# A hybrid mixer and expert block on one core: the first mixer's distances made earlier and read back

## The chip, the cores and the metric

The kernel runs on one core of a Trainium2 chip. The core has five engines with queues of their own: TensorE (PE) for matrix products, VectorE (DVE), ScalarE (ACT), GpSimd (POOL), and SyncE (SP), which here only issues DMAs. They meet through semaphores. The metric is the device time of one execution in microseconds (us).

## The reference, cut to what matters

One block of a language model on 1024 tokens of width 1024, float32: a norm, an input projection, two mixers of four heads each (gated linear attention and a gated delta rule), a router with 32 experts, an embedding gate and a last norm. The change touches the projection and the first mixer. That mixer works on chunks of 64 tokens:

```python
def step(S, inp):
    q_c, k_c, v_c, a_c = inp
    b = jnp.cumsum(a_c, axis=-2)
    diff = b[..., :, None, :] - b[..., None, :, :]
    dec = jnp.exp(jnp.where(causal, diff, -jnp.inf))
    attn = jnp.einsum('bhid,bhjd,bhijd->bhij', q_c, k_c, dec)
    o = einsum(q_c * jnp.exp(b), S) + einsum(attn, v_c)
    S = jnp.exp(b_last) * S + einsum(k_c * jnp.exp(b_last - b), v_c)
    return S, o
```

The running sum `b` differs in every column of the head, so the decay stands inside the sum over `d` and can't be taken out of the product of `q` and `k` at once.

## The kernel before, in words

Tokens and model columns are tiled by 128. The stages follow one another; each ends with a barrier of all engines, and the semaphores of a stage are cleared there.

**Input projection** (`project`). 23 pieces of 128 output columns, each in two halves of 512 tokens (a half is a unit), every unit 24 matmuls of split float32 (high and low parts). For each piece SP loads 512 KB of weights into one of two buffers, ScalarE makes the high part (`split`, L374), VectorE the low part (`split`, L525). The pieces come in a fixed order: two of the mixer's queries, the small one (gate, decays), twelve convolution parts `("qkv", j)`, then values, gates, and the mixer's keys. For each convolution part ScalarE copies the two halves out of PSUM (L477), VectorE runs four taps (L608, L611), then the `split` of the piece three parts on, ScalarE a sigmoid (L416), and VectorE the product into `g.qkvT[:, j, :]` (L617, counted by `silu_done`). After the taps of part 0 VectorE also makes the running sums `g.b` (semaphore `run_sum`). Later parts of VectorE's queue normalise `q` and `k` of the second mixer (reciprocals) and make the gate products. GpSimd only issues the stores of the values (`gv_dram`) and gates (`gates_dram`), in 24 DMAs that start once the values come out (L251).

**First mixer** (`gla`). Inside a chunk the pairs (i, j) are split by level: at level l, blocks of 2m = 2·2^l tokens, with i in the second half and j in the first half of a block. With the block's middle as a reference point the decay is a product of one factor of i and one of j. So per level and per pair of heads `p` there is a step: a distance tile `dist` (second halves: `b` minus the middle, made by VectorE in `q_distance`, L883; first halves: the middle minus `b`, made by GpSimd in `k_distance`, L729), its exponential (ScalarE, L842), the products `Q` (VectorE, `q_level`, L892) and `K` (GpSimd, L742), 32 matmuls of 64x64 on TensorE (L763), and two masked copies of the scores from PSUM into `A` (VectorE, `keep`, L900), one for each head of the pair. There are two diagonal steps without a decay (0 and 1) and twelve level steps (2 to 13). `dist`, `Q` and `K` have two buffers each, PSUM four pairs of banks: the products of step n wait for the matmuls of step n-2, the distances of step n for the products of step n-2. VectorE's queue in the loop is

```python
for n in range(len(STEPS)):
    keep(n)
    if n + 2 < len(STEPS):
        q_level(n + 2)
    if n + 4 < len(STEPS):
        q_distance(n + 4)
    if n + 2 >= len(STEPS):
        last_distance(n + 2 - len(STEPS))
```

Before the first two level steps ScalarE blanks both buffers of `Q` and `K` (L845). `keep_running` (L130) are matmuls whose result nobody reads: seven behind the diagonal steps, some more behind the last step. Then VectorE makes `kd` (L923) and `qe` (L929), TensorE turns the keys (L776) and forms the state updates (L790), which need the values `gv`, VectorE the states (L935). SP loads the 2 MB of `gv` as the first thing in the stage and the gate tiles behind it.

## Time and profile before

| | |
|---|---|
| median of 3 runs | 2462.55 us (2460.3 to 2464.43) |
| profiled execution, own time | 2468.2 us |
| its span in the profile | 2466.4 us |
| mean granted TensorE clock | 0.979 of full |
| busy share: PE, DVE, ACT, POOL | 97%, 47%, 24%, 13% |
| projection, first mixer, second mixer and the rest | 0 to 378 us, 378 to 470, from 470 on |

Times in the profile are microseconds from the start of the span; a busy TensorE is not TensorE at its peak. The granted clock is 1.00 at 2.4 GHz and 0.50 at 1.2 GHz. A timeline merges instructions of one kind that follow one another: start, length, engine, line, operation, tiles written and read, count, and in brackets the idle time before and what ended it.

### The profile page before, as it was taken

To read this page: it belongs to the slowest core of one execution; us is meant where nothing else is said; L and a number is where in the kernel's file an instruction comes from. 1 tells how busy PE (TensorE), PEld (TensorE's weight loads), DVE (VectorE), ACT (ScalarE), POOL (GpSimd) and SP (SyncE) were. 2 spreads that over 40 slices of the span, in tenths; PEclk is the share of its full clock that TensorE was granted. 3 is DMA by queue.
4 is the path that set the end of the run, shared out by engine and by line. 5 is a ranking of instruction groups with operands and counts; after the bars stand their busy time and mean duration, and the time that the engine had idled before them with its cause. 6 is when DMAs were issued, how large, how long until landed. Compare 5 with 4: busy or idle time off the path is not lost. (4 is left out here: it accounts for less than half of the span.)

```text
span 2466.4 us, 48435 instructions
## 1 busy us (share of the span) xinstructions
PE 2384.9 (97%) x19341; PEld 2192.8 (89%) x19342; DVE 1156.5 (47%) x1952; ACT 585.7 (24%) x1222; POOL 329.4 (13%) x347
## 2 busy tenths in 40 slices
PE   8999999989897999999999999999999999999798
PEld 6787787687575999999999999999999999999676
DVE  4666717675445333333433343444434334343485
ACT  4434423553322000101111111111111111111265
POOL 0000116162001000011000100100101000010230
PEclk9999997999997999999999999999999999999999
DMA  4111221000525866677887788898898888888552
GB/s 154 44 43 56 90 61 45 27 3 28 180 78 221 284 222 243 240 258 267 296 289 282 288 313 301 305 323 307 311 329 309 323 308 325 311 312 311 206 204 77
DMA packets 113981, 528.48 MB, mean 214 GB/s; under 512 B 15044, under 2 KB 38808, under 8 KB 64696
## 3 DMA queue, kind: packets, MB, share of 16 engines
q1 hardware_dynamic: 99160, 481.16, 54.8%
q0 software_dynamic: 14688, 45.37, 5.6%
q8 instruction: 106, 1.74, 0.3%
q14 instruction: 27, 0.22, 0.0%
HBM read 485.84 MB, written 40.63 MB: 213 GB/s over the span
## 5 line engine op out<-in xcount | busy, mean ns | idle before, releaser
L1957 PE MATMUL ex_psum<-ex_xT,weight_ring_a 128*128 128x134 f32 (+14 forms) x7168 | 898.3, 287 | 2.2 <-DVE ex_xT L1810 2.1
L1957 PEld LDWEIGHTS ex_psum<-ex_xT,weight_ring_a 128*128 128x128 f32 x7168 | 883.7, 191 | 3.6 <-issue 3.0
L1999 PE MATMUL ex_psum<-ex_hT,weight_ring_b 128*128 128x134 f32 (+14 forms) x4096 | 506.0, 286 | 0.0
L1999 PEld LDWEIGHTS ex_psum<-ex_hT,weight_ring_b 128*128 128x128 f32 x4096 | 503.0, 191 | 0.0
L1796 POOL DMA_INDIRECT ex_rows<-xn_dram,ex_list x164 | 156.7, 955 | 1358.5 <-DVE ex_list L1852 1310.7
L1967 DVE TENSOR_SCALAR ex_gate<-ex_psum,bias_gate_up 128x192 f32<-128x192 f32 x256 | 92.6, 403 | 519.6 <-PE ex_psum L1957 511.3
L1971 DVE TENSOR_SCALAR ex_up<-ex_psum,bias_gate_up 128x192 f32<-128x192 f32 x256 | 94.9, 412 | 391.1 <-PE ex_psum L1957 236.7
L1984 ACT ACTIVATE ex_sig<-ex_gate 128x384 f32<-128x384 f32 x128 | 67.0, 523 | 767.9 <-DVE ex_gate L1967 729.1
L2009 ACT ACTIVATE ex_yT<-ex_psum,bias_down 128x192 f32<-128x192 f32 x256 | 83.3, 437 | 502.1 <-PE ex_psum L1999 502.1
L2262 PE MATMUL project_psum<-n_hi,w_in_hi 128*128 128x512 f32 x464 | 187.2, 403 | 2.9 <-DVE n_lo L520 2.9
L2262 PE MATMUL project_psum<-n_lo,w_in_hi 128*128 128x512 f32 x464 | 182.3, 393 | 0.0
L2262 PE MATMUL project_psum<-n_hi,w_in_lo 128*128 128x512 f32 x464 | 182.0, 392 | 0.0
L1957 PE MATMUL ex_psum<-ex_xT,weight_ring_b 128*128 128x134 f32 (+14 forms) x1024 | 131.6, 286 | 2.1 <-issue 2.1
L1957 PEld LDWEIGHTS ex_psum<-ex_xT,weight_ring_b 128*128 128x128 f32 x1024 | 127.8, 191 | 3.2 <-issue 3.2
L2262 PEld LDWEIGHTS project_psum<-n_hi,w_in_hi 128*128 128x128 f32 x464 | 88.0, 190 | 23.7 <-issue 6.2
L2262 PEld LDWEIGHTS project_psum<-n_lo,w_in_hi 128*128 128x128 f32 x464 | 87.8, 189 | 19.3 <-issue 1.9
L2262 PEld LDWEIGHTS project_psum<-n_hi,w_in_lo 128*128 128x128 f32 x464 | 88.0, 190 | 18.8
L2017 DVE STREAM_TRANSPOSE ex_y<-ex_yT 128x1536 f32<-128x1536 f32 (+1 forms) x33 | 85.9, 2604 | 12.9 <-ACT ex_yT L2009 12.9
L1942 DVE STREAM_TRANSPOSE ex_xT<-ex_rows 128x1536 f32<-128x1536 f32 (+1 forms) x32 | 81.8, 2558 | 6.6 <-DMA ex_rows<-xn_dram,ex_list 6.6
L1979 DVE TENSOR_TENSOR ex_hT<-ex_up,ex_gate 128x384 f32<-128x384 f32 x128 | 71.4, 558 | 4.4
L1975 DVE TENSOR_TENSOR ex_gate<-ex_gate,ex_sig 128x384 f32<-128x384 f32 x128 | 70.6, 551 | 0.0
L1984 ACT ACT_TABLE_LOAD x32 | 41.1, 1283 | 88.4 <-DVE ex_gate L1967 88.4
(358 smaller groups left out, 2490.6 us busy)
## 6 DMA issues: line engine op xcount, KB each, us to landing
weight_ring_a<-in_w_gate_up SPq DMA_DIRECT2D x224, 1024.0 KB, 5.1
weight_ring_b<-in_w_down SPq DMA_DIRECT2D x128, 1024.0 KB, 7.0
weight_ring_b<-in_w_gate_up SPq DMA_DIRECT2D x32, 1024.0 KB, 7.1
y_dram<-ex_y SPq DMA_DIRECT2D x80, 192.0 KB, 6.1
w_in_pieces<-in_w_in SPq DMA_DIRECT2D x29, 512.0 KB, 3.6
y_dram<-ex_y SPq DMA_DIRECT2D x52, 128.0 KB, 5.5
project_work<-in_x SPq DMA_DIRECT2D x8, 512.0 KB, 7.4
gates_dram<-project_work POOLq DMA_DIRECT2D x16, 256.0 KB, 2.9
```

The source lines that it names most:

```text
L1796: pool.indirect_dma_start(out=self.rows[:, b, :], out_offset=None, in_=self.g.xn_dram.rearrange("t (a n) -> (t a) n", a=QUARTERS), in_offs ...
L1942: dve.transpose(self.xT[:, :, 0:n * SQ].rearrange("p j (b s) -> p j b s", s=SQ), self.rows[:, 0:n, :].rearrange("p b (r j) -> p j b r", r= ...
L1957: mm = pe.matmul(self.ps[:, bank, i * CAP:i * CAP + width], w[:, k, i * P:(i + 1) * P], self.xT[:, k, 0:width], start=(k == 0), stop=(k == ...
L1967: dve.tensor_scalar(gate[:, i], self.ps[:, gate_bank, i * CAP:(i + 1) * CAP], bias, 7.0, ALU.add, ALU.min).then_inc(self.gu_kept, 1)
L1971: dve.tensor_scalar(up[:, i], self.ps[:, up_bank, i * CAP:(i + 1) * CAP], bias, -7.0, ALU.add, ALU.max).then_inc(self.gu_kept, 1)
L1975: dve.tensor_tensor(gate, gate, self.sig[:, c % 2], ALU.mult).then_inc(self.act_step, 1)
L1979: dve.tensor_tensor(self.hT[:, 2 * c:2 * c + 2, :], up, gate, ALU.mult).then_inc(self.h_done, 1)
L1984: act.activation(self.sig[:, c % 2], self.gate[:, c % 2], ACT.Sigmoid, scale=1.702).then_inc(self.sig_done, 1)
L1999: mm = pe.matmul(self.ps[:, bank, first:first + width], w[:, i, j], self.hT[:, k, 0:width], start=(k == 0 and j % 2 == 0), stop=(k == KT - ...
L2009: act.activation(self.yT[:, j, :], self.ps[:, bank, first:first + CAP], ACT.Identity, bias=bias).then_inc(self.yT_kept, 1)
L2017: dve.transpose(self.y[:, 0:n, :].rearrange("p b (r j) -> p b j r", r=SQ), self.yT[:, :, 0:n * SQ].rearrange("p j (b s) -> p b j s", s=SQ) ...
L2262: mm = pe.matmul(out, left(k), right(k), start=(k == 0 and n == 0), stop=(k == tiles - 1 and n == 2))
```

## The change

The distances of all twelve level steps are made in the projection, by GpSimd, both halves of a step. It uses the last two parts of `g.qkvT`, which are not written until later, as two buffers, and stores each step (512 KB) to a DRAM tensor. The step n may start when `silu_done` reaches 1 + 3n//4. VectorE waits with the product of part `NQKV - 2` (the eleventh) until all stores are in. In the mixer SP loads the distances into four buffers of `dist`, in order; a load waits for the two products that used the buffer. `gv` and the gates stand behind them in SP's queue. ScalarE's exponentials wait for the loads. `keep` copies both heads of a step in one instruction of 128x1024 and waits for both.

```diff
 (project, GpSimd)
+            pool.wait_ge(run_sum, 2)
+            for n, (level, p) in enumerate(LEVEL_STEPS):
+                pool.wait_ge(silu_done, 1 + 3 * n // 4)
+                at = g.qkvT[:, NQKV - 2 + n % 2, :]
+                if n >= 2:
+                    pool.wait_ge(dist_out[n % 2], 16 * (n // 2))
+                first, second = block_halves(at, level)
+                b_first, b_second = block_halves(g.b[:, p, :], level)
+                middle = block_middle(g.b[:, p, :], level)
+                pool.tensor_tensor(first, middle, b_first, ALU.subtract).then_inc(dist_made, 1)
+                pool.tensor_tensor(second, b_second, middle, ALU.subtract).then_inc(dist_made, 1)
+                pool.wait_ge(dist_made, 2 * n + 2)
+                pool.dma_start(g.dist_dram[n], at).then_inc(dist_out[n % 2], 16)
+            for s in dist_out:
+                pool.wait_ge(s, 16 * len(LEVEL_STEPS) // 2).then_inc(dist_all, 1)
 (project, VectorE)
                 dve.wait_ge(sig_done, j + 1)
+                if j == NQKV - 2:
+                    dve.wait_ge(dist_all, 2)
                 dve.tensor_tensor(g.qkvT[:, j, :], acc[j % 2], sg, ALU.mult).then_inc(silu_done, 1)
+LEVEL_STEPS = [(l, p) for l in range(LEVELS) for p in range(2)]
+def block_halves(ap, level):
+    m = 1 << level
+    v = ap.rearrange("p (a i) -> p a i", i=2 * m)
+    return v[:, :, 0:m], v[:, :, m:2 * m]
+def block_middle(ap, level):
+    m = 1 << level
+    return ap.rearrange("p (a i) -> p a i", i=2 * m)[:, :, m - 1:m].to_broadcast([P, T // (2 * m), m])
 (gla)
+    DISTS = 4
-        dist = sb("gla_dist", [P, 2, T])
+        dist = sb("gla_dist", [P, DISTS, T])
 (gla, SP)
+            for n in range(2, len(STEPS)):
+                if n >= 2 + DISTS:
+                    sp.wait_ge(q_done, n - 1 - DISTS)
+                    sp.wait_ge(k_done, n - 1 - DISTS)
+                sp.dma_start(dist[:, n % DISTS, :], g.dist_dram[n - 2]).then_inc(dist_in[n % DISTS], 16)
             sp.dma_start(g.gv[:], g.gv_dram.rearrange("(t p) d -> p t d", p=P)).then_inc(gv_in, 16)
 (gla, GpSimd)
-            k_distance(2)
             pool.memset(A[:], 0.0).then_inc(zeroed, 1)
-            k_distance(3)
...
-                if n + 2 < len(STEPS):
-                    k_distance(n + 2)
 (gla, ScalarE)
-                act.wait_ge(q_dist, n - 1)
-                act.wait_ge(k_dist, n - 1)
-                act.activation(dist[:, n % 2, :], dist[:, n % 2, :], ACT.Exp, scale=1.0 / 16).then_inc(decay_done, 1)
+                act.wait_ge(dist_in[n % DISTS], 16 * ((n - 2) // DISTS + 1))
+                act.activation(dist[:, n % DISTS, :], dist[:, n % DISTS, :], ACT.Exp, scale=1.0 / 16).then_inc(decay_done, 1)
 (gla, VectorE)
-                for parity in range(2):
-                    dve.wait_ge(score_done, 2 * n + parity + 1)
-                    dve.copy_predicated(A[:, 2 * p + parity], mask.bitcast(I32).unsqueeze(1).to_broadcast([P, NT, C]),
-                                        ps[:, bank_of(n, parity), :].rearrange("p (t c) -> p t c", t=NT)).then_inc(kept, 1)
-            q_distance(2)
-            q_distance(3)
+                dve.wait_ge(score_done, 2 * n + 2)
+                dve.copy_predicated(A[:, 2 * p:2 * p + 2].rearrange("p a t c -> p (a t) c"), mask.bitcast(I32).unsqueeze(1).to_broadcast([P, 2 * NT, C]),
+                                    ps[:, bank_of(n, 0):bank_of(n, 1) + 1, :].rearrange("p a (t c) -> p (a t) c", t=NT)).then_inc(kept, 2)
...
-                if n + 4 < len(STEPS):
-                    q_distance(n + 4)
```

## Rows read from the trace of the kernel before

**Rows 1.** Time by stretch: PE, PEld, DVE, ACT, POOL busy; clock, DMA share, GB/s.
```profile
97.50:207.50 110.00, 110.00 (x495) 91.03 (x494) 78.38 (x74) 39.90 (x55) 0.00 (x0) 1.00 0.16 49
207.50:290.00 82.50, 82.50 (x360) 63.05 (x359) 69.12 (x25) 41.92 (x58) 8.43 (x11) 1.00 0.20 63
387.80:395.60 7.80, 5.59 (x193) 5.29 (x192) 7.73 (x10) 2.63 (x3) 6.54 (x5) 1.00 0.02 6
395.60:426.60 31.00, 29.13 (x576) 27.74 (x576) 29.98 (x36) 8.53 (x10) 25.10 (x18) 0.50 0.01 3
```

**Rows 2.** TensorE's timeline in the first mixer (two records to a matmul).
```profile
387.78 3.70 PE L763 MATMUL gla_psum<-gla_q_level,gla_k_level 64*64 64x64 f32 x128
393.20 1.91 PE L763 MATMUL gla_psum<-gla_q_level,gla_k_level 64*64 64x64 f32 x64 [1.73 <-DVE gla_q_level L892]
396.84 29.87 PE L763 MATMUL gla_psum<-gla_q_level,gla_k_level 64*64 64x64 f32 x576 [1.73 <-DVE gla_q_level L892]
```

**Rows 3.** Instructions on the distance tile: ns least/median/most, first and last start.
```profile
L883 DVE TENSOR_TENSOR gla_dist<-gla_b x12: 691/692/1527, 378.2 to 417.3; 128x512 f32<-128x512 f32 x12
L729 POOL TENSOR_TENSOR gla_dist<-gla_b x12: 1041/1547/1552, 378.3 to 417.3; 128x512 f32<-128x512 f32 x12
L842 ACT ACTIVATE gla_dist<-gla_dist x12: 1043/1057/1062, 381.2 to 419.0; 128x1024 f32<-128x1024 f32 x12
L892 DVE TENSOR_TENSOR gla_q_level<-gqkT,gla_dist x12: 695/1530/1764, 383.3 to 421.8; 128x512 f32<-128x512 f32 x12
L742 POOL TENSOR_TENSOR gla_k_level<-gqkT,gla_dist x12: 1262/1280/1513, 384.3 to 420.8; 128x512 f32<-128x512 f32 x12
```

**Rows 4.** VectorE's timeline: one level step of nine alike.
```profile
397.43 1.34 DVE L900 COPY_PREDICATED gla_scores<-gla_level_masks,gla_psum 128x512 f32<-128x512 int32 x2
398.66 1.53 DVE L892 TENSOR_TENSOR gla_q_level<-gqkT,gla_dist 128x512 f32<-128x512 f32 x1
```

**Rows 5.** GpSimd's timeline: the product of the same step.
```profile
398.38 1.27 POOL L742 TENSOR_TENSOR gla_k_level<-gqkT,gla_dist 128x512 f32<-128x512 f32 x1
```

**Rows 6.** DMA issues, projection (100 to 200 us) and mixer: size, us to landing.
```profile
w_in_pieces<-in_w_in SPq DMA_DIRECT2D x10, 512.0 KB, 3.4
...
gv<-gv_dram SPq DMA_DIRECT2D x1, 2048.0 KB, 9.8
gla_gate_in<-gates_dram SPq DMA_DIRECT2D x2, 256.0 KB, 10.0
```

**Rows 7.** ScalarE's timeline at the start of the mixer.
```profile
379.88 1.28 ACT L842 ACT_TABLE_LOAD   x1 [0.36 <-POOL gla_dist L729]
...
385.93 1.04 ACT L845 ACTIVATE gla_k_level<-constants 128x1024 f32<-128x1024 f32 x1
```

**Rows 8.** GpSimd's timeline in the projection: the first of 24 stores.
```profile
212.42 0.95 POOL L251 DMA_DIRECT2D gv_dram<-project_work  x1 [211.01 <-ACT project_work L426]
```

**Rows 9.** VectorE's timeline: second part's split, products of parts nine and eleven.
```profile
103.30 1.22 DVE L525 TENSOR_TENSOR w_in_lo<-w_in_pieces,w_in_hi 128x1024 fp32r<-128x1024 f32 x1
...
173.58 1.23 DVE L617 TENSOR_TENSOR qkvT<-project_work 128x1024 f32<-128x1024 f32 x1 [1.45 <-ACT project_work L416]
...
196.76 1.23 DVE L617 TENSOR_TENSOR qkvT<-project_work 128x1024 f32<-128x1024 f32 x1 [1.97 <-ACT project_work L416]
```

**Rows 10.** ScalarE's timeline: copies of the two halves of the fifth part.
```profile
116.70 0.59 ACT L477 COPY project_work<-project_psum 128x512 f32<-128x512 f32 x1 [3.82 <-PE project_psum L2262]
...
122.14 0.59 ACT L477 COPY project_work<-project_psum 128x512 f32<-128x512 f32 x1 [3.61 <-PE project_psum L2262]
```

**Rows 11.** TensorE's weight loads: the last two level steps, back to back.
```profile
420.70 5.82 PEld L763 LDWEIGHTS gla_psum<-gla_q_level,gla_k_level 64*64 64x64 f32 x128 [0.28 <-DVE gla_q_level L892]
```

**Rows 12.** VectorE's timeline behind the last step.
```profile
426.76 0.73 DVE L900 COPY_PREDICATED gla_scores<-gla_level_masks,gla_psum 128x512 f32<-128x512 int32 x1 [0.21 <-PE gla_psum L763]
427.39 1.21 DVE L910 TENSOR_TENSOR gla_q_level<-gla_b 128x1024 f32<-128x1024 f32 x1
...
435.86 1.32 DVE L935 SCALAR_TENSOR_TENSOR gla_states<-gla_states,gla_chunk_decay,gla_psum 128x128 f32<-128x128 f32 x4
```

More of the change, by code:

```diff
@@ L687, in gla @@
         rest_zeroed, blanked = sem("rest_zeroed"), sem("level_rows_zeroed")
[L688 removed]
+        masks_done, dist_in = sem("level_masks"), [sem(f"distances_in{i}") for i in range(DISTS)]
         score_done, kept = sem("scores"), sem("scores_kept")
@@ L875, in _ @@
         def _(dve):
-            def q_distance(n):
-                level, p = STEPS[n]
-                if n >= 4:
-                    dve.wait_ge(q_done, n - 3)
-                    dve.wait_ge(k_done, n - 3)
-                dve.tensor_tensor(halves(dist[:, n % 2, :], level)[1], halves(b[:, p, :], level)[1], middle(level, p), ALU.subtract).then_inc(q_dist, 1)
             def q_level(n):
@@ L891, in q_level @@
                     dve.wait_ge(blanked, 2 * (n - 2) + 1)
-                dve.tensor_tensor(halves(Q[:, n % 2, :], level)[1], halves(g.gqkT[:, p, :], level)[1], halves(dist[:, n % 2, :], level)[1],
-                                  ALU.mult).then_inc(q_done, 1)
+                dve.tensor_tensor(block_halves(Q[:, n % 2, :], level)[1], block_halves(g.gqkT[:, p, :], level)[1],
+                                  block_halves(dist[:, n % DISTS, :], level)[1], ALU.mult).then_inc(q_done, 1)
             def keep(n):
```

22 lines of the change are left out of this document (5 added, 17 removed).

## The prediction

> **What bounds the kernel now.** I read the page's busy shares first, then the time cut into stretches, then the waits and timelines inside the two stages that the change touches, then the DMA issues. TensorE is busy for 97% of the span (the table above), so only a stretch in which TensorE waits, or runs at the lower clock, can give time back. The input projection is no such stretch: from 97.5 to 207.5 us, and on to 290, TensorE is busy for the whole of the time [rows 1]. There VectorE has slack: 110.0 - 78.4 = 31.6 us idle in the first of these stretches and 82.5 - 69.1 = 13.4 in the second. GpSimd does nothing in the first.
>
> The first mixer's level steps are the stretch that can give. Between 387.8 and 395.6 us TensorE is busy 5.59 of 7.80 us at the full clock (2.4 GHz); from 395.6 to 426.6 it is busy 29.13 of 31.0 us, and the granted clock is 0.50, so 1.2 GHz [rows 1]. The timeline shows what TensorE did ahead of the fall: two steps back to back, 1.73 us idle, one step of 1.91 us, 1.73 us idle [rows 2]. VectorE was busy 29.98 of the 31.0 us [rows 1]: each wait of TensorE ends with VectorE's `q_level` [rows 2].
>
> Why is that product late? One step on VectorE is a distance, two masked copies and `q_level`; the product alone takes 0.695 us, but 1.53 in the median [rows 3]. In one step GpSimd's product starts at 398.38 and ends at 399.65; VectorE's starts at 398.66 and ends at 400.19, 0.54 us after GpSimd's [rows 4, 5]. So VectorE stood until GpSimd was done. GpSimd was late because it also makes half of the distance: 1.04 us at the least, 1.55 in the median [rows 3], and ScalarE's exponential needs both halves. Nine steps at 1.2 GHz started 3.41 us apart.
>
> **The change, part by part.**
>
> *Distances leave the mixer.* Twelve 0.69 us instructions leave VectorE and twelve of 1.55 leave GpSimd [rows 3]. The loop that remains is: step done, masked copy, `q_level` (beside GpSimd's product), step after next. The merged copy is not in the trace. Two single ones back to back take 1.34 [rows 4], which bounds it above, and one takes 0.73 [rows 12], which bounds it below; I take 1.26, which is 0.73 plus the 0.52, rounded up, by which a 1024-column VectorE subtraction (1.21) exceeds a 512-column one (0.69) [rows 3, 12]. VectorE then needs 1.26 + 0.69 = 1.95 us a step, with the wake-ups 2.0. GpSimd needs 1.28, ScalarE 1.06 [rows 3], TensorE 1.85 at the full clock (half of 3.70, [rows 2]). So 2.0 us a step, set by VectorE, if the clock stays up; bounds 1.85 (TensorE) and 2.65 (loads, below).
>
> *The start of the mixer.* The first exponential no longer waits for two subtractions but for a load. A lone 512 KB load landed 3.4 us after issue [rows 6]. SP issues at 378.2, so the data is there at 381.6 and ScalarE's table load starts at 381.7 instead of 379.88 [rows 7]: all that ScalarE does up to the second blanking of `K` comes 1.8 us later, its end at 386.97 + 1.8 = 388.8. The first `K` product moves from 384.3 to 386.1 and ends at 387.6, still under the seven `keep_running` matmuls, behind which step 2 starts at 387.78 [rows 2]; so it starts as before. `K` of step 3 runs 388.85 to 390.4 (1.51, the longest, [rows 3]), step 3 from 390.4 to 392.2. `K` of step 4 follows until 391.9, `q_level` 0.55 behind it, step 4 starts at 392.5. `K` of step 5 starts with step 3 done at 392.3 and ends at 393.8, `q_level` at 394.35, step 5 starts at 394.4. Eight more at 2.0 bring step 13 to 410.4 and its end to 412.25. Before it ended at 426.5. TensorE's idle pieces ahead of these steps are 0.75, 0.3 and then under 0.2 us, against 1.73 each time before, so I take the clock as staying at 2.4 GHz.
>
> *The ring of four loads.* A load for step n+4 goes out once both products of step n are done; 3.4 for landing, 1.06 for the exponential and wake-ups make 4.7, and GpSimd wants it when step n+2 ends, 5.85 later. So it hides, with 1.1 us to spare. If landing took 7.4, a full turn (7.4 + 1.06 + 1.27 + 0.55 + wake-ups) would be 10.6, or 2.65 a step.
>
> *Values loaded last.* 2 MB take 9.8 us to land, the two gate tiles 10.0 [rows 6]. They queue on SP behind the last distance, whose wait ends with step 9's products at about 402.4; they are in at about 414. The first state update, at 434.4 before, comes at about 421. Nothing, with 7 us of cover.
>
> *The tail.* Before, VectorE starts the second `last_distance` at 427.39, 0.89 us after the last step; products and `qe` follow until the first state at 435.86 [rows 12]. Now the copy of step 12 starts at 410.35, then a `last_distance` (1.2) and the merged last copy (1.26): the second `last_distance` starts at 414.0. Everything behind it moves with it: 427.4 - 414.0 = 13.4 us. (That is 14.25 on TensorE less 0.85 lost on VectorE.)
>
> *GpSimd in the projection.* 24 subtractions and 12 stores of 512 KB. VectorE's taps have two inputs in SBUF, like `q_level`; beside a GpSimd product `q_level` lost 1.53 - 0.695 = 0.84 [rows 3]. 24 of these are 20 us against 31.6 idle. Taken at the longest GpSimd distance, 1.55 each, and 0.95 for each issue [rows 8], it would be 48.6. I take the low end, as the row nearest in kind. The tight place is the start, where VectorE runs without a gap: four subtractions during the second part delay the split that ends at 104.5 [rows 9] by 4.2 at 1.04 each. TensorE wants that weight part, for the fifth convolution part, at 111.2: the copy of its first half starts at 116.70, when the unit ends, and a unit takes 5.44 [rows 10]. It holds by 2.5, and later parts by more. So nothing; with the cover gone it is one for one.
>
> The Trainium skill (SBUF — State Buffer, Who interferes with whom) says that the pair VectorE and GpSimd share is an exclusive lock: who starts first holds it for the whole instruction and the other blocks. [Rows 4, 5] agree: VectorE ended 0.54 us after GpSimd did. By that rule a tap that meets a subtraction pays the rest of it, 1.04 to 1.55, which makes 25 to 37 us against 31.6.
>
> *The new wait on VectorE* stands ahead of the eleventh part's product; behind it queue the next part's taps and the weight splits that TensorE needs. The last pair may start at 174.8, when the ninth product is done [rows 9]. Twice (1.04 + 1.3 for a tap in between), 0.95 for the issue and 3.4 for landing make 183.9; the product starts at 196.76. Hidden by 12.9. GpSimd's own queue next holds the values' stores, the first at 212.4 [rows 8]; free too.
>
> **Sum.** Projection 0, mixer -13.4. The profiled execution took 2468.2 us, of which 2466.4 span; it becomes 2454.8 and 2453.0. It lies 5.65 above the runs' median of 2462.55, so the median becomes **2449.1**.
>
> **Rivals.**
>
> *The clock falls all the same.* The start has TensorE idle 0.75 us between steps 2 and 3, and a late load adds to it. At 1.2 GHz two steps back to back took 5.82 us, 2.91 each [rows 11]; VectorE's 2.0 hides under that. Steps 4 to 13 then end at 392.5 + 29.1 = 421.6, 4.9 earlier, less 0.5 for the merged last copy: 4.4, time 2458.2. For it: TensorE was busy 94% for 31 us and stayed at 1.2 GHz, so once down it stays. Against: before, the clock outlasted one idle piece of 1.73 us and fell only after the second [rows 2]; now the pieces are 0.75 and 0.3. The Trainium skill (TensorE: Matmul & The Clock Gate, What's actually happening) has sustained activity release the throttle; [rows 1] show 31 us of it that did not.
>
> *The queued loads land together.* The gate tiles, an eighth of the size, landed 10.0 us after issue, behind the 2 MB [rows 6], which speaks for order in the queue and against this. If the first distance lands with the fourth, at worst 9.8 after issue, the start moves 6.4 further: 13.4 - 6.4 = 7.0, so 2455.6; if the clock falls with it, twelve steps at 2.91 from 392.4 end at 427.3, so 2464.
>
> *GpSimd takes too much from VectorE in the projection* (the other side). Place: the weight splits, which TensorE would wait for. VectorE's idle of 31.6 + 13.4 is used up first; to undo 13.4 and lose 4.9 more, the 24 subtractions must cost 63.3, or 2.64 us each. At 3 us each: 72 - 45 = 27 lost, 13.4 won, time 2476. Rows give 0.84 to 1.55, so it is unlikely; at 2 us each it merely eats 3 of the gain.
>
> **Chances.** Forecast 0.67; clock falls 0.16; loads together 0.07; projection 0.10. The forecast alone spans 2446 to 2453 (1.85 or 2.3 us a step, and the 2 us by which the runs scatter). For eight in ten I go to the second case: **2445 to 2460**. What a measurement of this kernel can tell from no change is about 0.2%, 4.9 us, so faster begins at 2457.6: faster 0.67 + 0.06 (part of the clock's case) = 0.73; same 0.10 + 0.07 (the rest of it, and the loads together) = 0.17; slower 0.10.
>
> **What would show it.** Granted clock 1.00 from 388 to 412; steps 2.0 us apart; `q_level` near 0.7 us; first exponential's table load at 381.7; first state at 422.5; TensorE still busy throughout 97 to 290 us with taps lengthened here and there. I am wrong if the clock reads 0.50 in the level steps, if a load is what the exponentials wait for beyond the first, or if TensorE waits in the projection for a weight split.

## The result, and the profile after

The changed kernel takes 2457.73 us (median of 14 runs, 2452.95 to 2462.24) against 2462.18 for the kernel before beside it (14 runs): by the medians it is 4.45 us faster, by the ratio of the runs, 0.9979 with a 95% interval of [0.9971, 0.9987], 5.2 us. Forecast were 13.4. The time lies in the range, near its upper end; the single time that was named missed by 8.6 us. The profiled execution took 2457.5 us, its span 2455.8.

The two spans differ by 10.6 us, which must not be read as the gain. Of that, 2.5 come ahead of the first mixer, which starts anywhere between 374.9 and 378.2 us in the traces of the kernels below, and 5.3 in the experts (1559.5 and 1554.2 us from their first tile to that of the final stage), where nothing was changed. So the stages are compared from the mixer's own start, ScalarE's first mask copy: 378.2 us before, 375.67 after. From there the first state update begins at +57.67 before and +53.38 after, the second mixer at +94.57 and +90.58. These 4.0 to 4.3 us are near what the runs show.

Time by stretch, after (columns as in [rows 1], which has the same stretches but the third):

```profile
97.50:207.50 110.00, 110.00 (x491) 91.16 (x491) 93.01 (x73) 39.63 (x55) 42.52 (x36) 1.00 0.31 110
207.50:290.00 82.50, 82.50 (x360) 63.03 (x359) 70.89 (x26) 41.91 (x58) 9.05 (x12) 1.00 0.22 68
378.20:387.80 9.60, 9.60 (x53) 5.07 (x48) 3.55 (x4) 8.81 (x10) 3.02 (x2) 0.66 0.64 229
387.80:395.60 7.80, 7.03 (x218) 6.04 (x218) 4.91 (x5) 1.09 (x2) 4.27 (x3) 0.96 0.39 128
395.60:426.60 31.00, 31.00 (x584) 27.61 (x580) 24.06 (x25) 12.33 (x15) 13.08 (x10) 0.57 0.52 172
```

In the projection TensorE is busy for the whole of both stretches, as in [rows 1]; VectorE has 14.6 us more in the first and still 17 idle. In the mixer VectorE is no longer full, DMA engines that moved 3 GB/s now move 172, and the granted clock is 0.66 where the stage starts and 0.57 over the last 31 us. TensorE's timeline (start, length, count, and in brackets the idle time before):

```profile
375.69 4.25 PE L780 MATMUL gla_psum<-gqkT 64*64 64x64 f32 x128 [1.75 <-PEq L116]
379.88 8.70 PE L130 MATMUL gla_psum<-constants 128*128 128x512 f32 x14
388.51 3.43 PE L780 MATMUL gla_psum<-gla_q_level,gla_k_level 64*64 64x64 f32 x128
392.70 26.54 PE L780 MATMUL gla_psum<-gla_q_level,gla_k_level 64*64 64x64 f32 x640 [0.76 <-DVE gla_q_level L900]
419.16 4.40 PE L130 MATMUL gla_psum<-constants 128*128 128x512 f32 x6
```

Against [rows 2]: two idle pieces of 1.73 us have become one of 0.76, and behind it ten steps run without a gap. The record of the clock is 1.2 GHz from 378.0 to 384.8 and from 395.0 to 422.3. VectorE, then GpSimd (the split of [rows 9]; one step; the second `last_distance`; the first states of [rows 12]):

```profile
105.51 1.21 DVE L542 TENSOR_TENSOR w_in_lo<-w_in_pieces,w_in_hi 128x1024 fp32r<-128x1024 f32 x1
...
400.44 1.34 DVE L907 COPY_PREDICATED gla_scores<-gla_level_masks,gla_psum 128x1024 f32<-128x1024 int32 x1 [0.79 <-PE gla_psum L780]
401.68 0.67 DVE L900 TENSOR_TENSOR gla_q_level<-gqkT,gla_dist 128x512 f32<-128x512 f32 x1
...
420.57 1.22 DVE L915 TENSOR_TENSOR gla_q_level<-gla_b 128x1024 f32<-128x1024 f32 x1
...
429.05 2.73 DVE L938 SCALAR_TENSOR_TENSOR gla_states<-gla_states,gla_chunk_decay,gla_psum 128x128 f32<-128x128 f32 x8
```

```profile
400.48 1.28 POOL L761 TENSOR_TENSOR gla_k_level<-gqkT,gla_dist 128x512 f32<-128x512 f32 x1 [1.42 <-PE gla_psum L780]
```

VectorE and GpSimd now wait for TensorE in each step, where TensorE waited for VectorE before. `q_level` takes 0.67 us, its length alone: it starts at 401.68, 0.08 us before GpSimd's product ends (400.48 + 1.28 = 401.76). The merged copy takes 1.34 us, what the two single ones took in [rows 4]. ScalarE at the start, and the loads:

```profile
377.02 1.28 ACT L858 ACT_TABLE_LOAD   x1
378.90 1.06 ACT L858 ACTIVATE gla_dist<-gla_dist 128x1024 f32<-128x1024 f32 x1 [0.60 <-DMA gla_dist<-distances_dram]
```

```profile
gla_dist<-distances_dram SPq DMA_DIRECT2D x12, 512.0 KB, 4.3
gv<-gv_dram SPq DMA_DIRECT2D x1, 2048.0 KB, 11.5
```

The table is loaded while ScalarE still waits for the first distance, so that load delays nothing. A queued distance lands 4.3 us after issue, a lone weight piece 3.4 [rows 6]; the values 11.5 against 9.8.

### The profile page after: what moved, and what is told of

It reads as the page before. It is cut to its first block and busy times, and to the rows that moved or that the text cites. A ratio compares the mean times of both kernels' runs of the same rounds, so it can differ in the third digit from the quotient of the medians.

```text
span 2455.8 us, 48449 instructions
## 1 busy us (share of the span) xinstructions
PE 2379.8 (97%) x19341; PEld 2189.9 (89%) x19342; DVE 1155.8 (47%) x1926; ACT 585.3 (24%) x1222; POOL 355.4 (14%) x371
## 3 DMA queue, kind: packets, MB, share of 16 engines
q1 hardware_dynamic: 100888, 487.45, 56.2%
## 5 line engine op out<-in xcount | busy, mean ns | idle before, releaser
L2265 PEld LDWEIGHTS project_psum<-n_hi,w_in_lo 128*128 128x128 f32 x464 | 87.1, 188 | 18.5
L2020 DVE STREAM_TRANSPOSE ex_y<-ex_yT 128x1536 f32<-128x1536 f32 (+1 forms) x33 | 85.9, 2603 | 12.9 <-ACT ex_yT L2012 12.9
```

The costliest lines, as they stand in the source:

```text
L2020: dve.transpose(self.y[:, 0:n, :].rearrange("p b (r j) -> p b j r", r=SQ), self.yT[:, :, 0:n * SQ].rearrange("p j (b s) -> p b j s", s=SQ) ...
L2265: mm = pe.matmul(out, left(k), right(k), start=(k == 0 and n == 0), stop=(k == tiles - 1 and n == 2))
```

## The experiments

Each kernel is the changed kernel with the edit shown, unless said otherwise; each was timed beside the kernel before. The stage's times come from each kernel's profile, in us from its first mask copy: start of step 2 (the first level step), end of the last step, first state, first instruction of the second mixer. The last column says when the clock was 1.2 GHz, also from there. A ratio stands for all runs of a kernel, the stage's times for one execution, and the two need not agree: order_filled and start_order start the second mixer within 0.3 us of each other, and their ratios are 0.9980 and 0.9966.

| kernel | ratio to before [95%] | step 2 | last step ends | first state | second mixer | clock low |
|---|---|---|---|---|---|---|
| before | 1 | 9.6 | 48.5 | 57.7 | 94.6 | 17.4 to 51.6 |
| changed | 0.9979 [0.9971, 0.9987] | 12.8 | 43.6 | 53.4 | 90.6 | 2.3 to 9.1, 19.3 to 46.6 |
| projection_only | 1.0002 [0.9993, 1.0011] | 9.6 | 48.2 | 57.4 | 94.1 | 17.3 to 51.4 |
| values_first | 1.0000 [0.9991, 1.0009] | 15.8 | 49.1 | 59.0 | 95.7 | 13.0 to 54.0 |
| fill_256 | 0.9981 [0.9971, 0.9991] | 9.6 | 39.1 | 48.9 | 88.2 | 50.1 to 57.0 |
| fill_128 | 0.9984 [0.9972, 0.9995] | 12.8 | 42.9 | 52.7 | 89.6 | 2.3 to 9.1, 39.8 to 46.6 |
| fill_shaped | 0.9992 [0.9982, 1.0003] | 14.3 | 44.2 | 54.0 | 90.7 | 0.4 to 10.6, 41.4 to 48.2 |
| before_filled | 1.0041 [1.0027, 1.0055] | 9.6 | 56.2 | 65.5 | 102.3 | 20.1 to 61.1 |
| start_order | 0.9966 [0.9954, 0.9978] | 8.3 | 40.4 | 50.2 | 87.4 | 16.2 to 43.5 |
| order_filled | 0.9980 [0.9967, 0.9992] | 8.3 | 40.5 | 50.3 | 87.1 | 37.5 to 44.4 |
| two_copies | 0.9971 [0.9961, 0.9981] | 14.4 | 45.3 | 54.5 | 91.4 | 0.6 to 10.8, 21.1 to 48.4 |
| fill_first | 0.9975 [0.9966, 0.9985] | 8.3 | 42.7 | 52.6 | 89.3 | 27.1 to 47.6 |
| three_buffers | 0.9980 [0.9970, 0.9990] | 8.0 | 43.0 | 52.8 | 89.6 | 13.5 to 47.6 |
| three_and_six | 0.9978 [0.9969, 0.9988] | 8.0 | 43.0 | 52.8 | 89.5 | 12.9 to 47.0 |
| fill_parts | 0.9960 [0.9948, 0.9972] | 8.3 | 38.6 | 48.4 | 85.6 | 27.6 to 41.2 |
| start_parts | 0.9961 [0.9947, 0.9975] | 8.3 | 40.4 | 50.3 | 87.0 | 17.5 to 44.8 |
| three_parts | 0.9972 [0.9961, 0.9982] | 8.1 | 40.9 | 50.7 | 87.5 | 14.2 to 44.9 |
| copies_parts | 0.9961 [0.9948, 0.9974] | 8.1 | 39.1 | 48.7 | 85.5 | 20.7 to 44.6 |

**Is the projection free?** The kernel before, with the twelve distances also made and stored in the projection, and never read.

```diff
 (kernel before, project: GpSimd, VectorE)
+            for n, (level, p) in enumerate(LEVEL_STEPS):
...
+                if j == NQKV - 2:
+                    dve.wait_ge(dist_all, 2)
```

> The kernel before with only the projection's part of the change: GpSimd makes and stores the distances, VectorE waits for the stores ahead of the eleventh part's product, and nobody reads them; the mixer is as before. Theory (VectorE's idle time covers it): TensorE busy throughout 97 to 290 us, VectorE 14 to 15 us busier there, time within 2 us of before. Rival (GpSimd's instructions and stores hold TensorE up, and eat part of the mixer's gain): 3 us or more slower.

1.0002: the part costs nothing that can be told (the interval goes from 1.7 us faster to 2.7 slower). Its time by stretch shows VectorE 14.1 us busier than in [rows 1], and TensorE without a gap:

```profile
97.50:207.50 110.00, 110.00 (x495) 91.10 (x494) 92.51 (x73) 39.76 (x55) 41.08 (x36) 1.00 0.30 110
```

So all that is missing is missing in the mixer.

**The order of the loads.** The values' load in front again.

```diff
+            sp.dma_start(g.gv[:], ...).then_inc(gv_in, 16)
             for n in range(2, len(STEPS)):
...
-            sp.dma_start(g.gv[:], ...).then_inc(gv_in, 16)
```

> The changed kernel with the values loaded first again, ahead of the distances. Theory (the loads run in the queue's order): the first distance lands behind 2 MB, about 10 to 11 us after issue instead of 2.8, step 2 starts 15 to 17 us after the stage's first copy instead of 9.6 to 12.8, the clock falls there, and the kernel is 3 to 7 us slower than the changed one, near the one before. Rival (the loads share the DMA engines evenly): the first distance lands at about 5 us and the time moves by under 2 us.

1.0000: the whole gain is gone. The first distance comes behind 2 MB; TensorE's timeline has the price of it (6.10 us idle behind the idle matmuls), and, against 8.70 us above, what those seven idle matmuls take while the clock is up:

```profile
380.08 6.28 PE L130 MATMUL gla_psum<-constants 128*128 128x512 f32 x14
392.46 33.38 PE L780 MATMUL gla_psum<-gla_q_level,gla_k_level 64*64 64x64 f32 x768 [6.10 <-POOL gla_k_level L761]
```

**The clock.** An idle matmul ahead of each level step from step 4 on fills TensorE's wait for the products: 256 columns (fill_256), 128 (fill_128), 512 ahead of step 4 and 128 after that (fill_shaped); and 256 in the kernel before (before_filled).

```diff
+                if n >= 4:
+                    pe.wait_ge(kept, 2 * (n - 3))
+                    wide = 256
+                    pe.matmul(ps[:, bank_of(n, 0), 0:wide], g.k[:, 0:P], g.k[:, P:P + wide], start=True, stop=True)
                 if n >= 2:
                     pe.wait_ge(q_done, n - 1)
                     pe.wait_ge(k_done, n - 1)
-                if n >= 4:
-                    pe.wait_ge(kept, 2 * (n - 3))
```

> The changed kernel with one idle matmul of 128x256 (0.43 us at the full clock, by half of a 128x512 one's 0.86) on TensorE ahead of each level step from step 4 on. Theory (the gain was lost because the clock fell at 395 us behind one idle piece of 0.76 us, and TensorE at 1.2 GHz set 2.70 us a step): the clock reads 1.00 in all level steps, the steps come 2.25 us apart (1.8 plus 0.43, TensorE), and the kernel is 3 to 6 us faster than the changed one, 7 to 10 faster than before. Rival (loads that land after 4.3 us, or the lock between VectorE and GpSimd, hold the step at 2.6 to 2.7 at any clock): clock up, steps still 2.6 to 2.7 apart, ScalarE's exponentials waiting for loads, time within 2 us of the changed kernel's.

> The same with idle matmuls of 128x128 (0.21 us). Theory: if the clock stays up the steps come 2.05 us apart, 5 to 9 us faster than the changed kernel; but 0.21 fills little of the 0.76 us ahead of step 4, so the clock may fall as without it, then 2.9 a step at 1.2 GHz (2.70 plus 0.21 or less) and 0 to 2 us slower than the changed kernel. Rival (loads or lock): 2.6 to 2.7 a step with the clock up.

> The same with one 128x512 idle matmul (0.86 us) ahead of step 4, over the only long idle piece, and 128x128 ones ahead of the later steps. Theory: clock 1.00 throughout the level steps, 2.05 us a step, 5 to 9 us faster than the changed kernel and 10 to 13 faster than before. Rival (loads or lock): 2.6 to 2.7 a step with the clock up, within 2 us of the changed kernel.

> Control: the kernel before with the idle matmuls of 128x256 and nothing else. Theory (there VectorE and GpSimd, with the distances in the loop, set 3.4 us a step, and the clock was only a follower): the clock may stay up, the steps stay 3.4 to 3.65 us apart, and the time is within 3 us of the kernel before. Rival (the clock alone was the bound in both kernels): the steps shorten to under 2.6 us and the kernel gains 8 us or more without the change.

With the fill the clock is 1.00 from the first filled step up to TensorE's stop inside step 12, and falls behind it (fill_128, fill_shaped), or through all steps (fill_256). fill_256 by stretch, and its TensorE timeline:

```profile
386.00:415.00 29.00, 27.99 (x745) 23.30 (x742) 22.60 (x23) 9.44 (x10) 17.31 (x12) 1.00 0.70 221
```

```profile
398.02 0.70 PE L772 MATMUL gla_psum<-constants 128*128 128x256 f32 x2
398.65 1.91 PE L782 MATMUL gla_psum<-gla_q_level,gla_k_level 64*64 64x64 f32 x64
400.49 0.70 PE L772 MATMUL gla_psum<-constants 128*128 128x256 f32 x2
...
410.67 0.91 PE L782 MATMUL gla_psum<-gla_q_level,gla_k_level 64*64 64x64 f32 x23 [0.89 <-issue]
```

A step starts 2.47 us after the last (398.65 less the same row one step before, 396.18). TensorE has no gap there: step and fill together set the pace. With 128 columns it is 2.26 (fill_128's row, less 395.84 for the one before):

```profile
398.10 1.91 PE L782 MATMUL gla_psum<-gla_q_level,gla_k_level 64*64 64x64 f32 x64
```

This refutes the rival of fill_256, that loads or the lock hold a step at 2.6 to 2.7 us at any clock: with the clock up it takes 2.26 to 2.47, and the 2.70 of the changed kernel is TensorE's own time at 1.2 GHz. But the forecast 2.0 would need the clock without the price of keeping it, and none of the three is faster than the changed kernel (0.9981, 0.9984, 0.9992 against 0.9979), where 3 to 9 us were expected.

fill_256's last step ends 4.5 us earlier than the changed kernel's, but 3.25 of that is the start, where TensorE's instructions are the same in both. The seven idle matmuls of fill_256, then fill_128:

```profile
378.39 6.28 PE L130 MATMUL gla_psum<-constants 128*128 128x512 f32 x14
```

```profile
380.78 8.70 PE L130 MATMUL gla_psum<-constants 128*128 128x512 f32 x14
```

Up to step 4 TensorE has the same instructions in the changed kernel, the three fill kernels and two_copies. Step 2 starts at +9.6 in fill_256, where the clock stayed up, and at 12.8 to 14.4 in the other four, where it fell; in values_first the same seven matmuls took 6.28 us too. So the fall at the start is not fixed by the kernel's instructions, and one trace doesn't say how often it comes.

before_filled is 10 us slower, where at most 3 were expected: its clock falls behind idle pieces of 1.10 us, and then fill and step together take 4.40 (the fill at 415.20, the next at 419.60). While its clock was up, two steps started 3.64 us apart (391.70 and 395.34), so the clock alone was not the bound before the change:

```profile
391.70 1.91 PE L765 MATMUL gla_psum<-gla_q_level,gla_k_level 64*64 64x64 f32 x64 [1.10 <-DVE gla_q_level L894]
...
411.95 3.32 PE L765 MATMUL gla_psum<-gla_q_level,gla_k_level 64*64 64x64 f32 x64
415.20 1.22 PE L755 MATMUL gla_psum<-constants 128*128 128x256 f32 x2
```

**The start.** In the changed kernel's trace step 2 starts with the end of the seven idle matmuls, which take 8.70 us at a fallen clock. start_order puts three ahead of the diagonals and two behind them; order_filled adds the fill of 256 columns.

```diff
+            keep_running(pe, ps[:, 7, :], g.k, 3)
             for n, (level, p) in enumerate(STEPS):
...
-                    keep_running(pe, ps[:, 7, :], g.k, 7)
+                    keep_running(pe, ps[:, 7, :], g.k, 2)
```

> The changed kernel with the seven idle matmuls between the diagonal steps and step 2 turned into three ahead of the diagonal steps and two behind them. Theory (step 2 waits for idle matmuls, not for its data: K of step 2 is done 7.85 us after the stage's first copy, the idle matmuls end at 9.6 at the full clock and at 12.8 when the clock fell): step 2 starts 8 to 9 us after the stage's first copy, and the clock does not fall in the stage's first 8 us. The level steps' own clock is not touched by this, so it may still fall at step 4; then 1 to 3 us faster than the changed kernel, by the start alone. Rival (the loads set the start): step 2 stays at 9.6 or later.

> Both edits: the idle matmuls at the start in the new order, and one of 128x256 ahead of each level step from step 4 on. Theory: step 2 at 8 to 9 us, full clock through step 13, 2.47 us a step as in the filled kernel; from the stage's first copy to the first state 47 us, against 57.7 before and 53.4 in the changed kernel; 8 to 11 us faster than before. Rival (what the steps win, later stretches lose by falling clocks): the stage is shorter and the time is not, 4 to 6 us faster than before, as the changed kernel.

TensorE's timeline of start_order:

```profile
375.56 2.81 PE L130 MATMUL gla_psum<-constants 128*128 128x512 f32 x6 [1.75 <-PEq L116]
378.30 3.43 PE L781 MATMUL gla_psum<-gqkT 64*64 64x64 f32 x128
381.66 1.99 PE L130 MATMUL gla_psum<-constants 128*128 128x512 f32 x4
383.83 1.91 PE L781 MATMUL gla_psum<-gla_q_level,gla_k_level 64*64 64x64 f32 x64 [0.19 <-POOL gla_k_level L761]
386.36 3.83 PE L781 MATMUL gla_psum<-gla_q_level,gla_k_level 64*64 64x64 f32 x128 [0.62 <-POOL gla_k_level L761]
390.54 25.35 PE L781 MATMUL gla_psum<-gla_q_level,gla_k_level 64*64 64x64 f32 x576 [0.35 <-DVE gla_q_level L901]
```

Step 2 starts at +8.3 instead of +12.8, now released by GpSimd's product, 0.19 us behind the idle matmuls. The second mixer starts 3.2 us earlier, and the ratio falls from 0.9979 to 0.9966, which is 3.2 us too, though the two intervals overlap. So the start cost the changed kernel some three of the nine that are missing, in the execution that was traced. Of the 4.5 us at step 2, 1.3 come from the order alone (9.6, with the clock up, to 8.3). The clock still falls, at +16.2. With the fill on top the clock falls only at +37.5, but the last step ends no earlier, and order_filled is 4.9 us faster than the kernel before (0.9980), where 8 to 11 were expected.

**The merged copy.** The two single copies of the kernel before in the changed kernel (two_copies).

```diff
-                dve.wait_ge(score_done, 2 * n + 2)
-                dve.copy_predicated(A[:, 2 * p:2 * p + 2]..., ps[:, bank_of(n, 0):bank_of(n, 1) + 1, :]...).then_inc(kept, 2)
+                for parity in range(2):
+                    dve.wait_ge(score_done, 2 * n + parity + 1)
+                    dve.copy_predicated(A[:, 2 * p + parity], ..., ps[:, bank_of(n, parity), :]...).then_inc(kept, 1)
```

> The changed kernel with the masked copy of a step split into one for each head again. Theory (at 1.2 GHz TensorE's 2.70 us a step hides VectorE's two copies, 1.34 against 1.35): steps still 2.70 apart once the clock is down, the last copy ends 0.6 us after the last step instead of 1.3, so the stage is up to 0.6 us shorter; within 2 us of the changed kernel. Rival (the merged copy is where the gain comes from): steps 3.0 or more apart and 3 us or more slower than the changed kernel.

0.9971 against 0.9979, with overlapping intervals: the merge is worth nothing that can be told. The steps start 2.69 us apart all the same, and from the last step to the first state it is 9.1 us with single copies and 9.8 with the merged one. VectorE's and GpSimd's timelines show what the second copy of a pair does to the product behind it:

```profile
404.00 1.29 DVE L900 TENSOR_TENSOR gla_q_level<-gqkT,gla_dist 128x512 f32<-128x512 f32 x1
```

```profile
403.48 1.26 POOL L761 TENSOR_TENSOR gla_k_level<-gqkT,gla_dist 128x512 f32<-128x512 f32 x1 [1.42 <-PE gla_psum L780]
```

`q_level` meets GpSimd's product again and ends at 405.29, 0.55 us after it: 1.29 instead of 0.67. At 2.7 us a step that hides behind TensorE. The Trainium skill (SBUF — State Buffer, Who interferes with whom) has the two engines' shared port pair locked for a whole instruction; these rows agree, with 1.29 us beside the product and 0.67 behind it.

**A shorter chain in the step.** fill_first is start_order with the products' waits ordered as in the fill kernels and the fill only ahead of step 4. three_buffers gives `Q` and `K` a third buffer, so that the products of step n+2 need not wait for the end of step n+1 (start as in start_order); three_and_six adds two buffers for the distances.

```diff
-                if n >= 4:
-                    dve.wait_ge(score_done, 2 * (n - 1))
+                if n >= 5:
+                    dve.wait_ge(score_done, 2 * (n - 2))
...
-                keep(n)
                 if n + 2 < len(STEPS):
                     q_level(n + 2)
+                keep(n)
```

> The kernel with three idle matmuls ahead of the diagonal steps and two behind them, plus a single one of 128x256 ahead of step 4, the place of the last idle piece before the clock fell. Theory (one idle piece decides): the clock stays at 1.00 through the level steps, which come 2.0 us apart with no idle matmul in them, 4 to 7 us faster than the same kernel without the single one. Rival (the level steps themselves, with short idle pieces between them, do not hold the clock): it falls within 10 us of step 4 all the same, 2.70 us a step behind that, within 2 us of the same kernel without it.

> The kernel with three idle matmuls ahead of the diagonal steps and two behind them, with a third buffer for Q and for K (in the space of the turned keys, not yet used) and q_level ahead of the masked copy in VectorE's queue, so that the products of step n wait for step n-3 and not for step n-2. Theory (the idle pieces come from two buffers, and without them the clock holds): no idle piece over 0.3 us between steps 3 and 13, clock 1.00, 1.8 to 2.0 us a step, 6 to 9 us faster than with two buffers. Rival (the ring of four loads sets the step at full clock: a turn of 4.3 for landing, 1.06 and 1.28 and waits is 7.8, 1.95 a step, and a load that lands later is met at once): exponentials wait for loads, TensorE idles 0.3 us or more in some steps, the clock falls again, under 3 us faster.

> The same with six buffers for the distances (two of them in the space of the states, not yet used). Theory that the loads do not bind: as with four, within 2 us of it. Rival (the ring of four binds at full clock): 3 us or more faster than with four, with 1.8 to 2.0 us a step and the clock up.

None beats start_order, where 4 to 9 us were expected of the first two: a shorter chain was not what was missing. Six buffers do as four do (0.9978 and 0.9980), so the ring of loads does not bind there. In all three the clock falls all the same. Their traces hold something that the changed kernel's does not: TensorE stands in the middle of a step, with its operands there, and the idle time is put down to "issue", which is time in which it waited for nothing that the profile shows. TensorE's timeline of fill_first:

```profile
392.56 3.47 PE L784 MATMUL gla_psum<-gla_q_level,gla_k_level 64*64 64x64 f32 x127 [0.49 <-issue]
...
401.96 2.06 PE L784 MATMUL gla_psum<-gla_q_level,gla_k_level 64*64 64x64 f32 x65 [1.62 <-issue]
404.31 3.31 PE L784 MATMUL gla_psum<-gla_q_level,gla_k_level 64*64 64x64 f32 x62 [0.28 <-issue]
410.56 8.89 PE L784 MATMUL gla_psum<-gla_q_level,gla_k_level 64*64 64x64 f32 x194 [2.94 <-issue]
```

The fill kernels have one such gap each, and so has order_filled. fill_256's row stands above; fill_128, fill_shaped and order_filled, each from its TensorE timeline:

```profile
415.01 0.91 PE L782 MATMUL gla_psum<-gla_q_level,gla_k_level 64*64 64x64 f32 x23 [1.94 <-issue]
```

```profile
416.31 0.91 PE L782 MATMUL gla_psum<-gla_q_level,gla_k_level 64*64 64x64 f32 x23 [1.66 <-issue]
```

```profile
412.58 0.80 PE L783 MATMUL gla_psum<-gla_q_level,gla_k_level 64*64 64x64 f32 x19 [1.02 <-issue]
```

In the three fill kernels the gap lies ahead of the last 23 records of step 12, at three different times. order_filled has two idle matmuls fewer in front, four records, and its gap is four records later, ahead of the last 19. A gap that stays with a place in TensorE's instructions, and moves with it, and not with a time or an operand, points at the instructions themselves: their code had not come. The list of DMA queues has some that the profile calls "instruction", with packets of code.

**Late code.** The values' load held until the last level step is done, and cut in four, each part waited for by the first matmul that reads it: in fill_first (fill_parts), start_order (start_parts) and three_buffers (three_parts); copies_parts is fill_parts with single copies.

```diff
-            sp.dma_start(g.gv[:], ...).then_inc(gv_in, 16)
+            sp.wait_ge(score_done, 2 * len(STEPS))
+            for i in range(4):
+                sp.dma_start(g.gv[:, 2 * i:2 * i + 2, :], ...).then_inc(gv_in[i], 16)
...
-                    pe.wait_ge(gv_in, 16)
+                if c % 4 == 0:
+                    pe.wait_ge(gv_in[c // 4], 16)
```

> fill_first with the values' load held until the last level step's matmuls are done and then made in four loads of 512 KB, each waited for by the first matmul that reads it. Theory 'late code': in fill_first TensorE had gaps of 0.49, 1.62, 0.28 and 2.94 us that no semaphore explains (releaser: issue), the last two inside the 11.9 us in which the 2 MB of values landed, and one packet of the instruction queue landed just before each restart; so the big load holds up TensorE's instructions. Then without it in the level steps the gaps go, the steps keep 2.25 to 2.5 us and the clock stays up: last level matmul 36 to 38.5 us after the stage's first mask copy (42.74 in fill_first), first state 46 to 49 (52.55), median 2450 to 2453. Rival 'late distances': the gaps come from the stage's own 512 KB loads or from the clock; then the steps stay as in fill_first, last level matmul at 41 to 44 us, and the held values can only cost, median 2455 to 2458.

> start_order with the values' load held and cut in the same way, and no fill matmul in the steps. Control for the held load alone: start_order's trace has no gap of TensorE that ends in issue, because its clock falls at the fourth step and its steps take 2.7 us. Theory 'late code': nothing to free, last level matmul 40 to 41 us after the first mask copy (40.36), first state 50 to 51 (50.16), median 2452 to 2454. Rival 'the values slow the loads of the distances, and these the steps': steps shorter, last level matmul at 37 to 39.

> three_buffers (a third buffer for Q and K, so that a step need not wait for the one before the last) with the values held and cut. Its two issue gaps were 0.88 us in the third level step, where the clock fell, long before the values' load, and 1.23 us inside it. Theory 'late code': the second gap goes, the first stays as long as the distance loads alone bring it: last level matmul 41 to 43 us (43.02), median 2455 to 2458; if the first gap is gone too, the clock stays up, the steps take 2.0 us and the last level matmul is at 33 to 36, median 2446 to 2450.

> fill_parts with the two masked copies per step of the kernel before in place of the merged one. Theory: the tail from the last level matmul to the first state is 9.1 us instead of 9.8, the steps as in fill_parts, median 0.3 to 1.5 us below fill_parts. Rival: the pair of copies takes VectorE 0.3 us longer per step and each step with it: 3 us above fill_parts.

TensorE's timeline of fill_parts:

```profile
392.49 3.51 PE L786 MATMUL gla_psum<-gla_q_level,gla_k_level 64*64 64x64 f32 x127 [0.46 <-issue]
...
401.59 2.04 PE L786 MATMUL gla_psum<-gla_q_level,gla_k_level 64*64 64x64 f32 x65 [1.32 <-issue]
403.94 11.32 PE L786 MATMUL gla_psum<-gla_q_level,gla_k_level 64*64 64x64 f32 x256 [0.32 <-issue]
```

The first three gaps are there at the same instructions; the fourth, ahead of the last 194 records, is gone, and 62 + 194 records run on as 256. The last step ends 4.1 us earlier (38.6 against 42.7). The same stretch by time shows it plainest, fill_first and then fill_parts:

```profile
407.60:410.50 2.90, 0.02 (x1) 0.00 (x0) 0.00 (x0) 0.00 (x0) 0.00 (x0) 0.50 1.03 373
```

```profile
407.60:410.50 2.90, 2.90 (x73) 2.90 (x71) 2.02 (x3) 0.00 (x0) 1.37 (x2) 0.50 0.00 0
```

In fill_first every engine stands while the DMA engines are full with the values. The list of DMA queues (packets, MB, share) has no packet of code in fill_first between 402 and 408 us and one between 408 and 411, ahead of the restart at 410.56; in fill_parts one came between 402 and 404:

```profile
q8 instruction: 1, 0.02, 2.1%
```

```profile
q8 instruction: 1, 0.02, 3.0%
```

One by one, these packets (16 KB each) start at 390.2, 394.7 and 399.5 us in fill_first, and the next runs from 408.1 to 409.1, 1.43 us ahead of the restart; in fill_parts they start at 390.1, 394.6, 399.4 and 403.9. Over all kernels here, eighteen idle pieces of TensorE in the level steps are put down to issue; thirteen of them, the nine longest among these, end 1.26 to 1.47 us behind the end of such a packet. The rows don't say which engine a packet is for; that it is TensorE's is argued from these restarts. What is shown is that in a kernel whose TensorE runs ahead the values' load makes the gap of 2.94 us, since it goes with the load. In the changed kernel a packet is late beside the values too (405.1, then 413.0), but at 2.70 us a step TensorE shows no gap. start_parts is the control: start_order had no gap, and start_parts (one of 0.79 us, at the start of the fourth level step, with no values on the way in either kernel) ends its last step at 40.4 like start_order; the ratios overlap. In three_parts the gap of 1.23 us is gone and the one of 0.88 is now 0.69; its last step ends 2.1 us earlier. The theory was right in those, but too bold in fill_parts: the gap of 1.32 us at 401.59 stays, with only distances on the way, the clock falls behind it (from +27.6), and the last step ends at 38.6, where 36 to 38.5 were expected. copies_parts has the shorter tail by 0.2 us (9.6 against 9.8), not by 0.7, and its clock falls 7 us earlier; the two cannot be told apart.

The best versions, start_order, start_parts, fill_parts and copies_parts, are between 0.9960 and 0.9966: some 8 to 10 us below the kernel before, and below the changed kernel by 3 to 5. Their intervals overlap with one another and, at the edge, with the changed kernel's, so that they are faster than it is likely and not shown. Their second mixer starts at 85.5 to 87.4 us, against 90.6, but so does order_filled's, at 0.9980.

## Why the prediction was wrong, step by step

*What bounds the kernel, and the projection: right.* TensorE had no gap there, and projection_only gives 1.0002. VectorE paid 14.6 us, not 20, for 24 subtractions (0.61 each, not 0.84). The taps ahead of the split took 7.06 us instead of 3.93, so the four subtractions delayed it by 3.1 us, not 4.2; it stands only 2.2 later in the trace (105.51 against 103.30), as VectorE's taps began 0.9 earlier. GpSimd's last store was issued at 175.3, so the new wait never held; the rival in which GpSimd takes too much is refuted.

*Level steps set by VectorE at 2.0 us: right while the clock is up.* `q_level` ends 1.93 and 2.06 us apart in the first pairs of steps of the loop. The merged copy was mis-sized (1.34, not 1.26), which changes little.

*"So I take the clock as staying at 2.4 GHz": this step failed.* Once the clock is down, steps are 2.70 us apart (the first behind the fall 3.02): seven distances between products make 19.2 us instead of 14.0, so 5.2 of the 9.1 us that the first state comes later than forecast (53.38 against 44.26, that is 422.46 - 378.2). I inferred from two idle pieces of 1.73 us ahead of the fall before that 0.75 and 0.3 would not do it. The record of the clock says otherwise even of the kernel before: there it fell at 395.6, 0.5 us into the second piece (395.1 to 396.8) and not behind it. In the changed kernel it fell at 395.0, when TensorE had worked for 2.3 us behind a single piece of 0.76; in start_order behind pieces of 0.62 and 0.35. So short pieces are no ground to take the clock as staying up. That such a piece is what brings it down is not shown: the fills close the pieces and add wider matmuls, both at once. VectorE's gain was real and went behind TensorE at half its clock. This is the rival "the clock falls all the same", priced at 2458.2; 2457.73 was measured. That it came so close is in part luck, for its parts were off in both directions: a step took 2.70 and not 2.91, and its start was 2.7 us later than that rival had it (the fourth row of TensorE's timeline above: step 4 at 392.70 - 375.67 = 17.0, forecast 392.5 - 378.2 = 14.3).

*Step 2 "starts as before": failed too in the traced execution, by 3.25 us* (+12.84 against +9.59). The late first load was not the reason: the exponential ran at 378.90, +3.23, and the table load, which I had put behind the wait, ran ahead of it. It was the seven idle matmuls: 8.70 us with the clock down for most of them, 6.28 with it up (values_first). start_order shows it: with two of them behind the diagonals the step starts at +8.3. I had costed those matmuls as cover and had not asked what they cost when the clock falls under them. In fill_256, with the same instructions up to there, the clock did not fall and the step held: what this miss is worth in the median is open.

*The ring of loads: right in effect, mis-sized in landing.* 4.3 us, not 3.4; GpSimd's product was never released by a load in the steps at 2.7 us, but always by TensorE. The sign that I had named, exponentials that wait for a load beyond the first, did appear: nine of the twelve, the first among them, waited for a load, 16.0 us in all, the longest wait here:

```profile
395.90 1.06 ACT L858 ACTIVATE gla_dist<-gla_dist 128x1024 f32<-128x1024 f32 x1 [5.07 <-DMA gla_dist<-distances_dram]
```

It cost nothing, as this exponential ends at 396.96 and GpSimd's product of that step starts at 400.48. So the sign was badly chosen. The rival "queued loads land together" is refuted: the first distance landed 3.2 us after its issue, with three more queued behind it, of which one took 7.7.

*Values last, hidden: right for the changed kernel.* The first state waited for no value, and values_first shows that the order is worth all of the gain. But in kernels whose TensorE keeps its clock longer, the same load stops it for up to 2.94 us.

*The tail* from the last step's end to the first state was 9.8 us, where 10.2 were forecast. *The sum:* start +3.25, steps +6.25 (30.72 against 24.47), tail -0.4, together 9.1 less than the 13.4.

What stays open: why the clock falls behind one idle piece of 0.76 us here and holds over 1.73 once in [rows 2]; why it falls at the start in some executions; what makes the gaps of 0.3 to 1.3 us that are left in fill_parts, where only distance loads are on the way (two of the three end 1.44 and 1.26 us behind a packet of code; the steps without any load were not tried); and why kernels with a shorter stage, such as order_filled, do not show all of it in their runs. Unchanged stages scatter by as much: the experts took 1554.2 to 1559.5 us in the traces of the kernels before and after.

## What to carry to other kernels

An engine's gain counts only up to the next engine at the clock that it will have: when VectorE stops being the bound, price the step at TensorE's 1.2 GHz as well as at 2.4, and let the trace's own low stretch speak for the lower. Cover made of idle matmuls grows when the clock falls (6.28 to 8.70 us here), so put it where nothing waits behind it. A trace is one execution: before a stage's time is put down to an edit, look at the same instructions in other kernels' traces. Work moved to an idle engine and read back is cheap if its loads are queued first and large loads that nobody needs yet are held back: they can stop an engine that reads none of their data.

## What the hardware showed that I had not expected

- TensorE without a gap at 1.2 GHz: in two_copies from 398.4 to 421.0 us it was busy for all of 22.6 us at a granted clock of 0.50, in 64x64 matmuls, as in [rows 1]. The Trainium skill (TensorE: Matmul & The Clock Gate, What's actually happening) has sustained activity release the throttle; by that the steps would have come back to 2.0 us. Two kernels now show long busy stretches that did not, and the measurement decides. In the eighteen traces the clock fell 22 times in the first mixer; no time did it rise again inside the 64x64 level steps. Twenty rises came under the idle 128x512 matmuls (384.8 and 422.3 in the changed kernel), two under other matmuls with 128 rows.

```profile
398.40:421.00 22.60, 22.60 (x536) 22.48 (x534) 21.25 (x26) 6.49 (x7) 12.45 (x9) 0.50 0.73 236
```

- One idle matmul of 128x256 between level steps costs 0.4 to 0.5 us of a step (2.47 against 1.93 to 2.06) at 2.4 GHz, and its record is 0.70; at 1.2 GHz it is 1.22 in before_filled.
- TensorE stood up to 2.94 us in the middle of a step, at a fixed place in its instructions, while a 2 MB load filled the DMA engines (share 1.03), and went on 1.43 us behind a 16 KB packet of code.
